# First attention: the exponents are multiplied by the reciprocal sums on VectorE

## The edit

The loop of 21 multiplies leaves GpSimd's program. VectorE does the multiply of all 24 steps right behind the reciprocals, in one instruction on all 1024 exponents, with the reciprocals broadcast along each row of them. TensorE waits for one semaphore in place of two.

```diff
-            for s in range(LAST_A):
-                pool.wait_ge(S["a_rec"], s + 1)
...
-                nc.gpsimd.tensor_tensor(p, p, r, ALU.mult).then_inc(S["a_norm"], 1)
...
                 nc.vector.reciprocal(RDEN[:, a:a + n], DEN[:, a:a + n]).then_inc(S["a_rec"], 1)
-                if s < LAST_A:
-                    return
+                w = 1024 // n
+                p, r = SA[:, j, :].rearrange("p (x n) -> p x n", x=n)[:, :, 0:w], RDEN[:, a:a + n].unsqueeze(2).to_broadcast([P, n, w])
                 dve.wait_ge(S["a_rec"], s + 1)
-                for c in range(n):
-
-                    o, w = (HA * c, LOW) if j == 0 else (257 * c, 256)
-                    ins = nc.vector.tensor_scalar(SA[:, j, o:o + w], SA[:, j, o:o + w], RDEN[:, a + c:a + c + 1], None, ALU.mult)
-                ins.then_inc(S["a_last"], 1)
+                nc.vector.tensor_tensor(p, p, r, ALU.mult).then_inc(S["a_norm"], 1)
...
-                if s < LAST_A:
-                    pe.wait_ge(S["a_norm"], s + 1)
-                else:
-                    pe.wait_ge(S["a_last"], s - LAST_A + 1)
+                pe.wait_ge(S["a_norm"], s + 1)
```

More of the change, by code:

```diff
@@ L59 @@
 STEPS = 3 * 8
-LAST_A = 3 * 7
 PLAIN = 4
@@ L497, in program @@
             xh xl lh ll sq sqs sqlow sqslow kown sums rb kv low pad nsink zero
-            a_nsk a_score a_ttr a_exp a_rec a_norm a_last a_tr a_ptd a_pta a_pv ao_hi ao_lo
+            a_nsk a_score a_ttr a_exp a_rec a_norm a_tr a_ptd a_pta a_pv ao_hi ao_lo
             s_score s_ttr s_exp s_rec s_norm s_tr s_pt s_pv s_out s_lo
@@ L712, in _ @@
             pool.dma_start(t["avT"], VTA[:, :, XW - P - NEWT:XW]).then_inc(S["out_kv"], 16)
-            for s in range(LAST_A):
-                pool.wait_ge(S["a_rec"], s + 1)
-                if s % 3 == 0:
-                    p, r = SA[:, 0, :].rearrange("p (x n) -> p x n", n=HA)[:, :, 0:LOW], RDEN[:, 0:2]
-                    r = r.unsqueeze(2).to_broadcast([P, 2, LOW])
-                else:
-                    p = SA[:, s % 3, :].rearrange("p (x n) -> p x n", n=HA // 2)[:, :, 0:256]
-                    r = RDEN[:, 4 * (s % 3):4 * (s % 3) + 4].unsqueeze(2).to_broadcast([P, 4, 256])
-                nc.gpsimd.tensor_tensor(p, p, r, ALU.mult).then_inc(S["a_norm"], 1)
             for m in range(KT):
@@ L1387, in _ @@
                     turned_a(s - 1)
-                if s == LAST_A - 1:
+                if s == STEPS - 4:
                     last_queries_a()
```

## What the kernel has to compute

```python
s = einsum(q, k) * HEAD_DIM ** -0.5 - slopes * dist      # -1e30 outside the window
lse = logaddexp(logsumexp(s, -1), sinks)
o = einsum(exp(s - lse), v)                              # the exponents over their sum, times the values
```

## Where the time went without the edit

| | |
|---|---|
| time, median of 3 (lowest to highest) | 1050.42 us (1048.68 to 1051.8) |
| time of the profiled execution | 1047.36 us |
| its span, slowest core (all cores) | 1045.6 us (1037.6 to 1045.6) |
| busy, share of the span: TensorE | 998.2 us, 95% |
| VectorE | 643.0 us, 61% |
| ScalarE | 458.0 us, 44% |
| GpSimd | 230.2 us, 22% |

### Profiler output for the unedited kernel

How to read it: one execution, slowest core, us unless ns; L and a number is a source line. 1 busy time by engine, 2 the same in 40 slices (tenths; PEclk the granted TensorE clock), 3 DMA queues, 4 the chain that set the end, 5 groups by cost and what they waited for, 6 DMA issues and landing times.

```text
span 1045.6 us, 17412 instructions; the slowest of 8 cores (1037.6 to 1045.6 us)
## 1 busy us (share of the span) xinstructions
PE 998.2 (95%) x7021; PEld 949.4 (91%) x7021; DVE 643.0 (61%) x978; ACT 458.0 (44%) x776; POOL 230.2 (22%) x206
## 2 busy tenths in 40 slices
PE   5999999899999999999999999999998997999896
PEld 5897878799999999999999999999997777999796
DVE  6476676744697842577634776435246426889863
ACT  7534545443435531254422544334144425766551
POOL 0042332202210000000000000034147214555562
PEclk9999999999999999999999999999999979999998
DMA  6710010112264432122231222225955002676660
GB/s 192 218 52 21 23 40 21 41 44 79 71 147 97 139 104 79 61 81 81 89 90 45 81 90 101 74 81 155 320 161 189 26 1 82 220 224 228 215 202 27
DMA packets 33761, 112.17 MB, mean 107 GB/s; under 512 B 4450, under 2 KB 5986, under 8 KB 33394
## 3 DMA queue, kind: packets, MB, share of 16 engines
q1 hardware_dynamic: 33298, 108.13, 33.4%
q0 software_dynamic: 384, 2.93, 0.9%
HBM read 107.42 MB, written 8.03 MB: 110 GB/s over the span
## 4 chain that ended last, share of the span: by engine, by line
PE 68%; DVE 15%; ACT 7%; issue 7%; POOL 3%; DMA 1%; SPq 0%; DVEq 0%; ACTq 0%; POOLq 0%
PE PS L1712 35%; PE PS L1892 21%; PE PS L1966 3%; DVE SA L1329 3%; ACT SA L946 3%; DVE T L1667 2%; PE PS L1967 1%; ACT WH L858 1%; PE PS L2074 1%; DVE SA L1322 1%; DVE WL L588 1%; DVE T L1583 1%; ACT WMORE L858 1%; POOL QB L790 1%; PE PS L2023 1%
## 5 line engine op out<-in xcount | busy, mean ns | idle before, releaser
L588 DVE TENSOR_TENSOR WL<-RAW,WH 128x1024 fp32r<-128x1024 f32 (+1 forms) x129 | 166.8, 1296 | 80.3 <-ACT WH L858 79.9
L858 ACT CAST WH<-RAW 128x1024 fp32r<-128x1024 f32 (+1 forms) x142 | 145.6, 1027 | 150.8 <-PE PS L1712 87.2
L1712 PE MATMUL PS<-XH,WH 128*128 128x324 f32 (+1 forms) x448 | 104.2, 314 | 11.7 <-DVE XL L1248 11.7
L1712 PE MATMUL PS<-XL,WH 128*128 128x324 f32 (+1 forms) x448 | 101.9, 309 | 0.0
L1712 PE MATMUL PS<-XH,WL 128*128 128x324 f32 (+1 forms) x448 | 101.9, 309 | 0.0
L1712 PEld LDWEIGHTS PS<-XH,WH 128*128 128x128 f32 x448 | 75.2, 191 | 20.1 <-issue 18.7
L688 POOL COPY SQS<-SQ 128x648 f32<-128x648 f32 x2 | 1.5, 727 | 374.8 <-ACT SQ L878 374.8
L1412 DVE TENSOR_TENSOR X<-PS,X 128x648 f32<-128x648 f32 x32 | 26.6, 833 | 91.4 <-PE PS L1712 91.4
L1712 PE MATMUL PS<-HH,WL 128*128 128x324 f32 x352 | 80.8, 311 | 0.0
L1712 PE MATMUL PS<-HL,WH 128*128 128x324 f32 x352 | 80.8, 311 | 0.0
L1712 PE MATMUL PS<-HH,WH 128*128 128x324 f32 x352 | 80.6, 310 | 0.0
(11 more groups left out here) (265 smaller groups left out, 2398.3 us busy)
## 6 DMA issues: line engine op xcount, KB each, us to landing
RAW<-in_w_gu SPq DMA_DIRECT2D x88, 512.0 KB, 4.6
RAW<-in_w_dn SPq DMA_DIRECT2D x32, 448.0 KB, 4.2
RAW<-in_w_dn SPq DMA_DIRECT2D x16, 512.0 KB, 4.2
RAW<-in_w_qB SPq DMA_DIRECT2D x12, 512.0 KB, 9.9
RAW<-in_w_qA SPq DMA_DIRECT2D x8, 512.0 KB, 5.6
RAW<-in_w_oA SPq DMA_DIRECT2D x8, 512.0 KB, 3.5
X<-in_xq SPq DMA_DIRECT2D x8, 324.0 KB, 9.4
XLOW<-in_xlow SPq DMA_DIRECT2D x8, 256.0 KB, 8.3
```

Of the source, the lines that this page charges most:

```text
L588: engine.tensor_tensor(lo, source(item), hi.bitcast(F32), ALU.subtract).then_inc(S[sem], 1)
L858: nc.scalar.copy(split(item)[0], source(item)).then_inc(S["wh"], 1)
L1712: ins = mm(PS[:, b + c, 0:width], w[:, k * P:(k + 1) * P], x[:, k, a:a + width], start=(k == 0 and n == 0), stop=(k == nk - 1 and n == 2))
```

## A guess before measuring

A loop through VectorE and ScalarE bounds the stage: 3.7 us added less 1.9 us returned per unit, 12.5 us over seven units, about 1 us hidden, so 1050.4 + 11.5 = 1062 us, range 1055 to 1067 us.

## Measured

Change in run time: +1.2%.

The changed kernel took 1065.94 us (median of 4; 1064.76 to 1067.02), the kernel before 1051.11 us beside it (median of 4; 1048.68 to 1059.45). The ratio is 1.012 with an interval of 1.0088 to 1.0151: slower by 13 us (9 to 16). The ratio is taken from runs in the fast state alone, so it is not that of the two medians, which lie 14.8 us apart.

The account below looks back on a forecast made before the run.

Parts of the forecast that it names:

- The mechanism: In the stage's loop through VectorE and ScalarE, work behind the reciprocal delays the next scores; three multiplies add 3.7 us.
- What came back: The 128x4 copies into SA, held up by GpSimd's multiply, should shrink and give a unit back 1.9 us.
- The price of the multiply: One 128x1024 multiply on VectorE behind the reciprocal takes 1.23 us, against 1.89 us on GpSimd.
- seven units at 1.8 us: Net loss in the units GpSimd served: 3.7 us added less 1.9 us returned per unit, 12.5 us in all.
- the 1.47 us: Per-unit gain forecast from the 1.63 us copy into SA shrinking once GpSimd no longer multiplies.
- The way to a faster kernel: TensorE's 10.8 us wait before the stage's transposes is the limit: near 1043 us; chance of over 0.3% faster 0.06.

## Afterwards

### Why the prediction held, and where it was off

The forecast was 1062 us, from 1055 to 1067; measured 1065.94 us. The mechanism was right; the size of the loss in the stage was put too low.

**The main cause.** The multiply was put into a loop that VectorE and ScalarE go through step by step: scores, exponents, sums, reciprocals, next scores. GpSimd's multiply stood beside this loop, VectorE's stands in it, at 1.23 us and about 1.26 us with its wait. The loop's time for a unit of three steps went from 17.68 to 19.61 us. With the multiply of the third step of each unit alone on VectorE, the unit grew by 1.28 us and the stage by 8.3 us. With the first step's multiply alone there, where a copy shrank in return, the time stayed. VectorE's busy time would have cost the same in both, about 5 us; that the loop sets the price is shown. Three multiplies make 3.8 us in a unit, 1.9 us came back, and the stage, with seven units whose multiplies moved, grew by 13.4 us (134.1 to 147.5 us); the kernel's time rose by 1.2% (0.9 to 1.5%).

**What came back: right, but for the first step.** The forecast said that small copies of the sinks, 1.63 and 0.60 us long, were held up by GpSimd's multiply and would shrink to 0.16 us. They did; only in the first step was there nothing to give back, as said below. With the first step's multiply alone on VectorE, the 1.63 us copy fell to 0.16 us and the time stayed (ratio 0.9992); with the copies only moved to where GpSimd is idle, and its multiplies kept, the kernel became 0.4% faster. The second step's share was not run alone; by subtraction it is 13.4 + 1.2 - 8.3 = 6.3 us of the stage, where the first step's multiply alone had made the stage 1.2 us shorter. The Trainium skill (SBUF — State Buffer, "Who interferes with whom") says that GpSimd and those VectorE operations that use the shared port pair lock each other out for a whole instruction, and that ops with at most one SBUF input outside the two-port modes do not contend. The trace agrees: the copies from SBUF to SBUF issued while GpSimd multiplied ended within 0.03 us of its 1.9 us, while a subtraction with one input in PSUM takes 0.54 us beside it and 0.55 us without it.

**The price of the multiply: right.** 1.23 us were read from another instruction of the same shape, and 1.23 us were measured, with the broadcast operand making no difference. The Trainium skill (VectorE: DVE Perf Modes, the section on the TRN2 errata) has (N + 151) / 0.96 ns for an fp32 addition, an estimate of 1.22 us for N = 1024. The trace agrees.

**What was mis-sized.** The forecast added 11.5 us: seven units at 1.8 us, less 1 us that was to hide in VectorE's waits for TensorE in the first and the last of the 21 moved steps. Four terms came out otherwise:

- A unit cost 1.93 us, not 1.8.
- In the first step the multiply did hide: VectorE's wait for the next scores fell from 1.59 to 0.31 us. But the copy behind it had taken only 0.15 us before, so the 1.47 us did not come back there, and the first unit still cost 1.8 us.
- In the last step it hid on two of the eight cores: VectorE had waited 1.10 us for TensorE's scores, and the wait went away. On the other six the granted clock was 0.54 to 0.81 over these scores (1.00 on the two), they took 2.41 to 3.68 us where they had taken 1.98 us, and VectorE waited 0.24 to 1.51 us for them again.
- The last unit, where one large multiply takes the place of two or four small ones, was forecast at no difference and added 0.4 us (by the starts of its reciprocals, before and after).

So the stage lost 12.5 us on the core that lost least and 14.1 us on the one that lost most. That seven times 1.93 us comes near the median of 13.4 us is chance.

**The way to a faster kernel did not come.** The forecast named one, at 1043 us: TensorE's 10.8 us of waiting for GpSimd's product would be the limit, and a product ready 0.7 us sooner would free most of them. The product did come 0.7 us sooner after the reciprocals, but TensorE's wait grew to 14.4 us, as each unit is 1.93 us longer with the same work for TensorE. TensorE's side is close, though: when the loop was shortened by 1.9 us a unit by moving the copies, only 0.66 us came through before TensorE with GpSimd's product set the unit; and when VectorE's multiply was put behind the next scores, a loop through TensorE took over and the kernel went to 1079 us, 3.2% above the kernel before.

**Left open.** The delay of the stage reaches the end, as forecast. On core 0 the span grew by 16.4 us, 14.1 of them in this stage. What the later stages add differs by core and goes with a lower granted clock in the records (on core 6, 0.93 from 300 to 400 us, where it was 1.00 before); what causes it was not tried.

### What to carry to other kernels

Before work moves to an engine that is mostly idle, find the loop that sets the step and look where in that engine's program order the work will stand: here 1.23 us inside the loop cost 1.28 us a time on an engine that was idle for 38% of the kernel. When an engine is relieved, look at the instructions that ran beside it: an operation that is ten times as long there as elsewhere, and ends with the other engine's, is a price that goes away, but only as far as the next loop lets it.

### What the runs showed that was not expected

TensorE's granted clock fell at times in this stage in the kernels where TensorE waited more. In the windows from 80 to 200 us of the slowest core it was 1.00 before. After, two stretches of 20 us stood at 0.91 of full speed (us, busy us of PE, PEld, DVE, ACT and POOL, granted clock, DMA share, GB/s):

```profile
100.00:120.00 20.00, 17.83 (x144) 14.64 (x140) 13.97 (x39) 9.06 (x29) 0.00 (x0) 0.91 0.10 28
...
160.00:180.00 20.00, 18.26 (x146) 15.31 (x144) 13.86 (x38) 9.06 (x29) 0.00 (x0) 0.91 0.08 27
```

TensorE's busy time in a stretch does not tell which: one with 17.72 us, from 120 to 140 us, stayed at 1.00. With the multiply behind the next scores, these stretches stood at 0.83 to 0.91; there, after a wait of 2.94 us, eight transposes took 1.97 us and not 1.09: the lower of the two levels, 1.2 GHz in place of 2.4. In the changed kernel TensorE waited 1.76 us ahead of the transposes at 103.07 us. They took 1.09 us, but the product with the values right behind them took 1.86 us, at a granted clock of 0.50 from 105 to 106 us; after a wait as long, ahead of 142.29 us, both took 1.09 us. As the loop through VectorE set the unit, it stayed at 19.61 us through these dips of the changed kernel; only in the last of the moved steps, where VectorE waits for TensorE, did one cost time.
